# A two-layer encoder on eight cores: in layer 1, the half rows weighted behind their additions, an earlier set of transposes, and every low part made by VectorE

## The chip, the cores and the metric

The kernel runs on the 8 cores of one Trainium2 chip, four cores on each of two dies. Every core runs the same program on its own share of the tokens and needs nothing from the others. A core has a matrix engine (TensorE, PE in the profile), three engines for elementwise work (VectorE or DVE, ScalarE or ACT, GpSimd or POOL), and SyncE (SP), from whose queue nearly all loads are issued. The metric is the time of one execution in device microseconds on the slowest core.

## What is computed

A trunk of two encoder layers and a last RMSNorm, in float32, for two requests of 256 and 512 tokens:

```python
def encoder_layer(x, ...):
    h = rms_norm(x, attn_norm, NORM_EPS)
    proj = h @ w_in
    ...
    o_g = gqa_attention(q_g, k_g, v_g).reshape(B, S, GQA_Q)
    ...
    o_d = diff_attention(q_d[..., 0, :], q_d[..., 1, :], k_d[..., 0, :], k_d[..., 1, :], v_d, lam)
    ...
    x = x + jnp.concatenate([o_g, o_d], axis=-1) @ w_out
    h = rms_norm(x, ffn_norm, NORM_EPS)
    gate, up = jnp.split(h @ w_gate_up, 2, axis=-1)
    return x + (jax.nn.silu(gate) * up) @ w_down
```

The model width is 1024, the feed-forward width 2816. There are 8 grouped query heads and 4 differential heads.

## The kernel before

Each core holds four tiles of 128 tokens and answers for one of them. In layer 0 it computes all four tiles, since their keys and values are needed in layer 1; in layer 1 it computes keys and values of all four, and queries, output projection and feed-forward part of its own tile alone (`NQ = (4, 1)`).

**Products in three parts.** A float32 product is made of three matmuls: every operand is split into a high part, rounded to TensorE's format, and a low part, the rest. `mm3` multiplies high by high, low by high and high by low. The weights come in 184 chunks of 128 x 1024 elements (512 KB), in the order of the list `STREAM`. For each chunk SP issues a load into a raw buffer (L511), ScalarE copies it into the high part `w_hi` (L669), and a subtraction makes the low part `w_lo`: on VectorE (L951), or on GpSimd (L607) for the 19 chunks for which `low_on_pool` says so. Those are two chunks of layer 1's output projection and, in layer 1's feed-forward part, every chunk whose number leaves 3 when divided by 4.

**What frees what.** There are six slots of high and low parts in the feed-forward part. A high part waits until TensorE has used the chunk that had its slot before. A raw buffer is loaded again when its low part is made; SP issues the loads in the order of the stream and so waits for low parts in that order. `SPLIT_AT` sets, for each chunk that TensorE works on, which later chunk is split beside it (up to five ahead); `split_beside` writes those splits into the queues of ScalarE and VectorE.

**Layer 1's output projection and the start of its feed-forward part**, around 750 to 780 us. The projection has two halves of 512 columns with four chunks each: `("out", 1, 0, 0..3)` and `("out", 1, 1, 0..3)`. Behind a half VectorE adds it to the residual row (`add_out`, L1221) and weights this half row with the gain of the norm (`gained_half`, L989). TensorE transposes the weighted half row (L1412), ScalarE and VectorE make the high and low part of the transposed half (`transposed_high`, L705; `transposed_low`, L997), and these are one operand of the gate and up products. The factor of the norm, the inverse root of the mean square, is applied behind the products. TensorE makes the first set of these transposes in the second half of the output projection, behind the chunk that `out_half1` names.

**The feed-forward part of layer 1** takes the 2816 columns in five groups of 512 and one of 256 (`WIDE`): four gate chunks, four up chunks, and with the next group the four chunks of `w_down` (12 in a group; the last group has two gate and two up chunks). In a group TensorE transposes the gated product of the group before (L1694) behind the last gate chunk. That product comes from VectorE (`gate_up`, L1238, the gated row), and its transposed form is split by ScalarE (L845) and VectorE (L1250).

GpSimd has beside its low parts the small steps of the norms; at the end of attention it scales each differential head (`head_rms`, L560, L562, L602), which TensorE then transposes (L1545).

All orders in this stage are written out by hand, engine by engine, in the order in which the code emits them. The engines are tied by semaphores alone.

Of the kernel before, what the change touches and what calls it, by code (L numbers as in the profile page):

```python
# [176 lines left out]
def low_on_pool(n):  # L177

    return STREAM[n] in (("out", 1, 0, 3), ("out", 1, 1, 1)) or STREAM[n][0] in ("wide_gate", "wide_up", "row_down") and n % 4 == 3


# [35 lines left out]
def build(nc, x_seq, w_in, w_out, gqa_q_norm, gqa_k_norm, lam_vectors, sub_gains, gains, w_gate_up, w_down,  # L217
          ident_c, rope_c, laminit_c, y):
    ctx = ExitStack()
    with ctx:  # L220
# [113 lines left out]
        w_lo_done = [Signal("w_lo_done"), Signal("w_lo_done_pool")]  # L334
# [96 lines left out]
        def split_done(n):  # L431

            own = low_on_pool(n)
            return w_lo_done[own].sem, w_lo_done[own].at(0, sum(low_on_pool(m) == own for m in range(n)))
# [113 lines left out]
        def _(pool):  # L548
# [55 lines left out]
            def low(n):  # L604
                pool.wait_ge(w_hi_done.sem, w_hi_done.at(0, n))
                s = SPLIT_SLOT[n]
                pool.tensor_tensor(w_lo[s][:, :], w_raw[RAW_SLOT[n]], w_hi[s][:, :].bitcast(F32),  # L607
                                   ALU.subtract).then_inc(w_lo_done[1].sem, 1)

# [32 lines left out]
            squares_beside = AT[wide_chunks(0)[1]]  # L642
            for n in range(CHUNKS):
                if low_on_pool(n):
                    low(n)
                if n == SPLIT_AT[squares_beside][-1]:
                    row_rms(1, 1, 0)
# [8 lines left out]
        def _(act):  # L656
# [193 lines left out]
            for l in range(L):  # L850
# [46 lines left out]
                else:  # L897
                    split_beside("out", l, 1, 1)
                    split_beside("out", l, 1, 2)
                    transposed_high(l, 1, 0, [0])  # L900
# [45 lines left out]
        def _(dve):  # L946
            def low(n):
# [4 lines left out]
                                  ALU.subtract).then_inc(w_lo_done[0].sem, 1)  # L952

            def split_beside(*chunk):
                for n in SPLIT_AT[AT[chunk]]:
                    if not low_on_pool(n):
                        low(n)
# [300 lines left out]
            for l in range(L):  # L1258
# [45 lines left out]
                for t in range(nq):  # L1304
                    add_out(l, 0, t)
                split_beside("out", l, 1, 0)
# [9 lines left out]
                else:  # L1316
                    gained_half(0)
                    split_beside("out", l, 1, 1)
                    split_beside("out", l, 1, 2)
                    transposed_low(l, 1, 0, [0])  # L1320
                    split_beside("out", l, 1, 3)
                    add_out(l, 1, 0)
                    gained_half(1)

# [57 lines left out]
        def _(pe):  # L1382
# [221 lines left out]
            def out_half1(l, t):  # L1604
# [4 lines left out]
                for i in range(4):  # L1609
# [10 lines left out]
                    if NQ[l] == 1 and i == 2:  # L1620

                        transpose_rows(l, 1, 0, [0])
# [287 lines left out]
```

## Time and profile before

| | |
|---|---|
| time, median of 3 runs | 878.53 us (878.07 to 882.2) |
| span of the profiled execution, slowest core (core 1) | 876.9 us |
| spans of the 8 cores | 871.3 to 876.9 us |
| TensorE busy in the span | 834.5 us, 95% |
| VectorE busy | 534.7 us, 61% |
| ScalarE busy | 404.2 us, 46% |
| GpSimd busy | 141.3 us, 16% |
| low parts on VectorE | 149, mean 1378 ns |

The profiled execution's own span is 876.9 us; the runs' time holds a little more than the span. The shares are means over stages that differ: attention and projections up to 320 us, layer 0's feed-forward part up to 640 us, layer 1 behind it. A matmul's end is modelled, so that a row of 0.39 us may be followed by the next after 0.23 us; how TensorE moves on is read from the starts.

### The profile page before, as it was taken

The numbers are of one execution on the slowest core, as the hardware profiler recorded it, in microseconds if no ns is written. First come the engines' busy times: TensorE is split into PE (matmuls) and PEld (weight loads), VectorE is DVE, ScalarE is ACT, GpSimd is POOL, SyncE is SP. The second block draws the span as 40 slices with busy tenths as digits, with TensorE's granted clock in tenths as the row PEclk, the third lists the DMA queues.
The fourth block names the chain that finished last, engine by engine and source line by source line (L and its number), as shares of the span: only waits on it lengthen the run. The fifth ranks groups of instructions, "written<-read, shape, count | busy, mean of one in ns | idle before, by whom it ended". The sixth has DMA issues, their size and how long they took to land.

```text
span 876.9 us, 12586 instructions; the slowest of 8 cores (871.3 to 876.9 us)
## 1 busy us (share of the span) xinstructions
PE 834.5 (95%) x5046; PEld 686.5 (78%) x5046; DVE 534.7 (61%) x735; ACT 404.2 (46%) x714; POOL 141.3 (16%) x173
## 2 busy tenths in 40 slices
PE   5899999998999999999999999999999998799996
PEld 4788877866788888888888888888888776578775
DVE  5657469899754543343343343343278599689994
ACT  5443329888633522222213213223155548688772
POOL 2132002137411000000000000000011000635551
PEclk9999999999999999999999999999999999999998
DMA  8833220000032733323323323323026506799970
GB/s 203 250 97 100 92 93 6 3 1 2 1 99 69 192 97 96 96 73 120 97 73 120 96 73 120 96 74 118 25 73 195 190 2 205 250 292 334 312 239 24
DMA packets 85580, 102.99 MB, mean 117 GB/s; under 512 B 3473, under 2 KB 53009, under 8 KB 85522
## 3 DMA queue, kind: packets, MB, share of 16 engines
q1 hardware_dynamic: 84944, 100.09, 36.9%
q0 software_dynamic: 576, 2.10, 0.8%
q8 instruction: 40, 0.66, 0.3%
q14 instruction: 18, 0.15, 0.1%
q10 hardware_dynamic: 2, 0.00, 0.0%
HBM read 101.65 MB, written 0.52 MB: 117 GB/s over the span
## 4 chain that ended last, share of the span: by engine, by line
PE 71%; DVE 19%; DMA 2%; ACT 2%; issue 2%; SPq 1%; POOL 1%; DVEq 0%; POOLq 0%; ACTq 0%
PE bank L1385 12%; PE bank L1387 12%; PE bank L1386 12%; PE bank L1634 9%; PE bank L1636 9%; PE bank L1635 9%; DVE w_lo L951 9%; PE bank L1490 3%; DVE neg_max L1141 3%; DMA w_raw<-in_w_in 2%; DVE probT L1162 2%; PE bank L1482 2%; DVE stage L1157 1%; PE bank L1477 1%; PE bank L1429 1%
## 5 line engine op out<-in xcount | busy, mean ns | idle before, releaser
L669 ACT ACTIVATE w_hi<-w_raw 128x1024 fp32r<-128x1024 f32 x161 | 168.4, 1058 | 308.3 <-PE bank L1636 149.9
L951 DVE TENSOR_TENSOR w_lo<-w_raw,w_hi 128x1024 fp32r<-128x1024 f32 x149 | 202.8, 1378 | 160.9 <-ACT w_hi L669 160.2
L1385 PE MATMUL bank<-w_hi,hT 128*128 128x512 f32 (+1 forms) x448 | 172.3, 385 | 2.8 <-ACT stage L744 2.4
L1387 PE MATMUL bank<-w_hi,hT 128*128 128x512 f32 (+1 forms) x448 | 168.3, 376 | 0.0
L1386 PE MATMUL bank<-w_lo,hT 128*128 128x512 f32 (+1 forms) x448 | 168.1, 375 | 0.0
L1634 PE MATMUL bank<-hT,w_hi 128*128 128x512 f32 (+1 forms) x368 | 140.0, 381 | 0.1
L1635 PE MATMUL bank<-hT,w_hi 128*128 128x512 f32 (+1 forms) x368 | 139.8, 380 | 0.0
L1636 PE MATMUL bank<-hT,w_lo 128*128 128x512 f32 (+1 forms) x368 | 139.8, 380 | 0.0
L1385 PEld LDWEIGHTS bank<-w_hi,hT 128*128 128x128 f32 x448 | 86.4, 193 | 19.0 <-ACT stage L744 2.8
L1387 PEld LDWEIGHTS bank<-w_hi,hT 128*128 128x128 f32 x448 | 85.9, 192 | 15.2
L1386 PEld LDWEIGHTS bank<-w_lo,hT 128*128 128x128 f32 x448 | 86.6, 193 | 13.8
L1385 PE MATMUL bank<-w_hi,actT_hi 128*128 128x512 f32 x220 | 85.9, 391 | 0.2 <-DVE actT_lo L1243 0.2
L1387 PE MATMUL bank<-w_hi,actT_lo 128*128 128x512 f32 x220 | 85.6, 389 | 0.0
L1386 PE MATMUL bank<-w_lo,actT_hi 128*128 128x512 f32 x220 | 85.6, 389 | 0.0
L1634 PEld LDWEIGHTS bank<-hT,w_hi 128*128 128x128 f32 x368 | 69.2, 188 | 13.3 <-DVE hT L997 0.4
L1635 PEld LDWEIGHTS bank<-hT,w_hi 128*128 128x128 f32 x368 | 69.2, 188 | 13.2
L1636 PEld LDWEIGHTS bank<-hT,w_lo 128*128 128x128 f32 x368 | 69.2, 188 | 13.1
L560 POOL TENSOR_TENSOR ms<-ss,eps_col 128x1 f32<-128x1 f32 x13 | 2.7, 204 | 411.8 <-ACT junk L686 411.8
L1490 PEld LDWEIGHTS bank<-v,probT 128*128 128x128 f16 x1200 | 51.1, 99 | 15.3 <-issue 6.9
L1490 PE MATMUL bank<-v,probT 128*128 128x64 bf16 (+1 forms) x1200 | 56.7, 203 | 4.7 <-DVE probT L1162 3.8
L1256 DVE TENSOR_TENSOR x<-x,bank 128x512 f32<-128x512 f32 x48 | 32.7, 685 | 44.7 <-PE bank L1387 44.7
L765 ACT ACTIVATE stage<-bank,neg_max 128x512 f32<-128x512 f32 x80 | 54.3, 688 | 8.5 <-DVE neg_max L1141 8.4
(122 smaller groups left out, 1029.0 us busy)
## 6 DMA issues: line engine op xcount, KB each, us to landing
w_raw<-in_w_gate_up SPq DMA_DIRECT2D x75, 512.0 KB, 4.8
w_raw<-in_w_down SPq DMA_DIRECT2D x37, 512.0 KB, 4.8
w_raw<-in_w_in SPq DMA_DIRECT2D x36, 512.0 KB, 4.5
w_raw<-in_w_out SPq DMA_DIRECT2D x13, 512.0 KB, 3.8
stage<-in_w_gate_up SPq DMA_DIRECT2D x7, 512.0 KB, 7.0
x<-in_w_gate_up SPq DMA_DIRECT2D x6, 512.0 KB, 7.0
x<-in_w_down SPq DMA_DIRECT2D x6, 512.0 KB, 9.4
x<-in_x_seq SPq DMA_DIRECT2D x4, 512.0 KB, 8.2
```

What stands on the lines that cost most here:

```text
L669: act.activation(w_hi[SPLIT_SLOT[n]][:, :], w_raw[RAW_SLOT[n]], ACT.Copy).then_inc(w_hi_done.sem, 1)
L765: act.activation(prob[:, b, h, :], bank[:, 2 * b + h, :], ACT.Exp, bias=neg_max[:, b, h:h + 1], accum_out=row_sum[:, e % ROWS, h:h + 1]).t ...
L951: dve.tensor_tensor(w_lo[s][:, :], w_raw[RAW_SLOT[n]], w_hi[s][:, :].bitcast(F32), ALU.subtract).then_inc(w_lo_done[0].sem, 1)
L1141: dve.tensor_reduce(neg_max[:, b, :], bank[:, 2 * b:2 * b + 2, :], AX.X, ALU.max, negate=True).then_inc(max_done.sem, 1)
L1256: dve.tensor_tensor(xs, xs, bank[:, down_bank(g, c, t), :], ALU.add).then_inc(down_added.sem, 1)
L1385: pe.matmul(out, a_hi, b_hi, start=first, stop=False)
L1386: pe.matmul(out, a_hi, b_lo, start=False, stop=False)
L1387: return pe.matmul(out, a_lo, b_hi, start=False, stop=last)
L1490: last = pe.matmul(out, probT[:, b, a, k, :], v[i][:, k, vcol:vcol + width], start=(k, a, i) == terms[0], stop=(k, a, i) == terms[-1])
L1634: pe.matmul(o, hi[:, k, :], a_hi, start=k == 0, stop=False)
L1635: pe.matmul(o, hi[:, k, :], a_lo, start=False, stop=False)
L1636: last = pe.matmul(o, lo[:, k, :], a_hi, start=False, stop=k == KT - 1)
```

## The change

Three things in layer 1:

- `low_on_pool` and the second semaphore go: VectorE makes the low parts of all chunks, GpSimd none. Each now stands where `split_beside` puts it. GpSimd keeps the row's inverse root (`row_rms(1, 1, 0)`).
- `gained_half(0)` stands directly behind `add_out` of the first half, ahead of the splits of the second half's first chunk; `gained_half(1)` directly behind the second addition, ahead of the splits beside chunk 3.
- TensorE makes the first transposes behind chunk 1 of the second half, not behind chunk 2. ScalarE's and VectorE's parts of the transposed half (`transposed_high`, `transposed_low`) move ahead of the splits beside chunk 2.

The core of the diff, from top to bottom: the order of low parts, GpSimd's queue, ScalarE's, VectorE's, TensorE's.

```diff
-def low_on_pool(n):
-    return STREAM[n] in (("out", 1, 0, 3), ("out", 1, 1, 1)) or STREAM[n][0] in ("wide_gate", "wide_up", "row_down") and n % 4 == 3
...
         def split_done(n):
-            own = low_on_pool(n)
-            return w_lo_done[own].sem, w_lo_done[own].at(0, sum(low_on_pool(m) == own for m in range(n)))
+            return w_lo_done.sem, w_lo_done.at(0, n)
...
-            squares_beside = AT[wide_chunks(0)[1]]
-            for n in range(CHUNKS):
-                if low_on_pool(n):
-                    low(n)
-                if n == SPLIT_AT[squares_beside][-1]:
-                    row_rms(1, 1, 0)
+            row_rms(1, 1, 0)
...
                     split_beside("out", l, 1, 1)
+                    transposed_high(l, 1, 0, [0])
                     split_beside("out", l, 1, 2)
-                    transposed_high(l, 1, 0, [0])
                     split_beside("out", l, 1, 3)
...
                 for n in SPLIT_AT[AT[chunk]]:
-                    if not low_on_pool(n):
-                        low(n)
+                    low(n)
...
                 for t in range(nq):
                     add_out(l, 0, t)
+                if nq == 1:
+                    gained_half(0)
                 split_beside("out", l, 1, 0)
...
-                    gained_half(0)
                     split_beside("out", l, 1, 1)
+                    transposed_low(l, 1, 0, [0])
                     split_beside("out", l, 1, 2)
-                    transposed_low(l, 1, 0, [0])
-                    split_beside("out", l, 1, 3)
                     add_out(l, 1, 0)
                     gained_half(1)
+                    split_beside("out", l, 1, 3)
...
-                    if NQ[l] == 1 and i == 2:
+                    if NQ[l] == 1 and i == 1:
                         transpose_rows(l, 1, 0, [0])
```

VectorE's queue from the end of attention to the low part of the first transposed half. `hT` with `sub_gain` is the low part of a mix row, `x<-x,bank` the addition, `stage<-x,gain` the weighting, `hT<-bank,hT` the low part of the transposed half; the numbers are those of the slots. Before:

```order
L1175 SCALAR_TENSOR_TENSOR hT<-bank,sub_gain,hT 128x128 [waits mixT_hi_done] x3
L951 TENSOR_TENSOR w_lo0<-x,w_hi0 128x1024 [waits w_hi_done]
L951 TENSOR_TENSOR w_lo2<-w_raw9,w_hi2 128x1024 [waits w_hi_done]
L1221 TENSOR_TENSOR x<-x,bank 128x512 [waits out_done]
L951 TENSOR_TENSOR w_lo3<-w_raw10,w_hi3 128x1024 [waits w_hi_done]
L951 TENSOR_TENSOR w_lo4<-w_raw11,w_hi4 128x1024 [waits w_hi_done]
L989 TENSOR_TENSOR stage<-x,gain 128x512 [waits gain_loaded1,out_added]
L951 TENSOR_TENSOR w_lo0<-w_raw13,w_hi0 128x1024 [waits w_hi_done]
L951 TENSOR_TENSOR w_lo1<-w_raw14,w_hi1 128x1024 [waits w_hi_done]
L997 TENSOR_TENSOR hT<-bank,hT 128x512 [waits hT_hi_done]
```

In the same place of the changed kernel:

```order
L934 TENSOR_TENSOR w_lo3<-x,w_hi3 128x1024 [waits w_hi_done]
L1157 SCALAR_TENSOR_TENSOR hT<-bank,sub_gain,hT 128x128 [waits mixT_hi_done] x3
L934 TENSOR_TENSOR w_lo0<-x,w_hi0 128x1024 [waits w_hi_done]
L934 TENSOR_TENSOR w_lo1<-x,w_hi1 128x1024 [waits w_hi_done]
L934 TENSOR_TENSOR w_lo2<-w_raw9,w_hi2 128x1024 [waits w_hi_done]
L1203 TENSOR_TENSOR x<-x,bank 128x512 [waits out_done]
L971 TENSOR_TENSOR stage<-x,gain 128x512 [waits gain_loaded1,out_added]
L934 TENSOR_TENSOR w_lo3<-w_raw10,w_hi3 128x1024 [waits w_hi_done]
L934 TENSOR_TENSOR w_lo4<-w_raw11,w_hi4 128x1024 [waits w_hi_done]
L934 TENSOR_TENSOR w_lo5<-w_raw12,w_hi5 128x1024 [waits w_hi_done]
L934 TENSOR_TENSOR w_lo0<-w_raw13,w_hi0 128x1024 [waits w_hi_done]
L979 TENSOR_TENSOR hT<-bank,hT 128x512 [waits hT_hi_done]
```

The weighting moved from behind two low parts to directly behind the addition; three low parts came in (slots 3, 1 and 5), the first of them ahead of three mix rows; and one low part that stood ahead of the transposed half's now stands behind it.

TensorE's queue in the second half of the output projection, where the half row is transposed (`bank<-ident,stage`). Before:

```order
L1385 MATMUL bank<-w_hi2,hT 128x512
L1386 MATMUL bank<-w_lo2,hT 128x512
L1387 MATMUL bank<-w_hi2,hT 128x512
L1412 MATMUL bank<-ident,stage 128x128 [waits hT_lo_done,h_half_ready]
L1412 MATMUL bank<-ident,stage 128x128 x3
L1385 MATMUL bank<-w_hi3,hT 128x512 [waits w_lo_done]
```

In the changed kernel:

```order
L1369 MATMUL bank<-w_lo1,hT 128x512
L1370 MATMUL bank<-w_hi1,hT 128x512
L1395 MATMUL bank<-ident,stage 128x128 [waits hT_lo_done,h_half_ready]
L1395 MATMUL bank<-ident,stage 128x128 x3
L1368 MATMUL bank<-w_hi2,hT 128x512 [waits w_lo_done]
L1369 MATMUL bank<-w_lo2,hT 128x512
```

The four transposes moved from behind the chunk in slot 2 to ahead of it, so that two chunks of the second half stand behind them and not one.

## Rows read from the trace of the kernel before

**Rows 1.** Cores: span in us and mean granted TensorE clock.
```profile
core 1: 876.9 us, clock 0.988
```

**Rows 2.** Core 1's stretches: us, busy PE, PEld, DVE, ACT, POOL; PEclk, DMA, GB/s.
```profile
754.00:757.00 3.00, 2.76 (x7) 2.26 (x8) 1.25 (x2) 2.25 (x3) 2.53 (x2) 0.54 0.03 13
...
767.00:771.00 4.00, 3.75 (x13) 2.52 (x12) 4.00 (x5) 2.60 (x3) 0.52 (x1) 0.61 0.90 223
...
822.00:840.00 18.00, 17.20 (x78) 13.92 (x79) 18.00 (x13) 13.59 (x14) 8.96 (x3) 1.00 0.99 313
...
857.00:863.00 6.00, 5.68 (x33) 5.51 (x34) 4.50 (x6) 3.81 (x5) 0.00 (x0) 0.75 0.00 0
```

**Rows 3.** TensorE's queue: start, us, engine, line, op, out<-in, count, idle before.
```profile
754.24 0.47 PE L1545 MATMUL bank<-ident,mix 128*128 128x128 f32 x1 [1.17 <-POOL mix L602]
...
766.64 0.66 PE L1412 MATMUL bank<-ident,stage 128*128 128x128 f32 x4 [3.69 <-DVE stage L989]
...
769.52 0.79 PE L1385 MATMUL bank<-w_hi,hT 128*128 128x512 f32 x1 [0.25 <-DVE hT L997]
...
776.74 0.39 PE L1385 MATMUL bank<-w_hi,hT 128*128 128x512 f32 x1
...
787.63 0.60 PE L1694 MATMUL bank<-ident,gated 128*128 128x128 f32 x4
...
804.78 0.66 PE L1694 MATMUL bank<-ident,gated 128*128 128x128 f32 x4 [0.18 <-DVE gated L1238]
...
822.31 0.66 PE L1694 MATMUL bank<-ident,gated 128*128 128x128 f32 x4 [0.49 <-DVE gated L1238]
...
839.83 0.66 PE L1694 MATMUL bank<-ident,gated 128*128 128x128 f32 x4 [0.49 <-DVE gated L1238]
...
857.32 1.12 PE L1694 MATMUL bank<-ident,gated 128*128 128x128 f32 x4 [3.04 <-DVE gated L1238]
```

**Rows 4.** VectorE's queue in order of time, same columns.
```profile
758.47 2.50 DVE L951 TENSOR_TENSOR w_lo<-w_raw,w_hi 128x1024 fp32r<-128x1024 f32 x1 [0.85 <-ACT w_hi L669]
760.88 0.68 DVE L1221 TENSOR_TENSOR x<-x,bank 128x512 f32<-128x512 f32 x1
...
766.51 2.35 DVE L951 TENSOR_TENSOR w_lo<-w_raw,w_hi 128x1024 fp32r<-128x1024 f32 x2
...
821.51 0.74 DVE L1238 SCALAR_TENSOR_TENSOR gated<-bank,rstd,silu 128x512 f32<-128x512 f32 x1
```

**Rows 5.** GpSimd's queue in order of time, same columns.
```profile
751.49 0.61 POOL L602 TENSOR_SCALAR mix<-mix,orstd 128x128 f32<-128x128 f32 x1
752.65 0.19 POOL L560 TENSOR_TENSOR oms<-oss,eps_row 128x1 f32<-128x1 f32 x1 [0.55 <-ACT junk L786]
...
754.16 2.37 POOL L607 TENSOR_TENSOR w_lo<-x,w_hi 128x1024 fp32r<-128x1024 f32 x1
757.09 2.79 POOL L607 TENSOR_TENSOR w_lo<-x,w_hi 128x1024 fp32r<-128x1024 f32 x1 [0.56 <-ACT w_hi L669]
```

**Rows 6.** Low parts by tile: duration ns min/median/max, first and last start us.
```profile
L607 POOL TENSOR_TENSOR w_lo<-w_raw,w_hi x12: 2588/2818/3307, 762.0 to 852.9; 128x1024 fp32r<-128x1024 f32 x12
...
L951 DVE TENSOR_TENSOR w_lo<-w_raw,w_hi x36: 1209/1215/3433, 758.5 to 857.2; 128x1024 fp32r<-128x1024 f32 x36
```

**Rows 7.** ScalarE's queue in order of time, same columns as group 3.
```profile
750.47 1.06 ACT L669 ACTIVATE w_hi<-x 128x1024 fp32r<-128x1024 f32 x1
...
755.02 1.99 ACT L669 ACTIVATE w_hi<-x 128x1024 fp32r<-128x1024 f32 x2
...
851.78 2.22 ACT L669 ACTIVATE w_hi<-w_raw 128x1024 fp32r<-128x1024 f32 x2 [0.58 <-PE bank L1387]
```

**Rows 8.** Who SP's queue waited for from 720 us on: us, times, longest.
```profile
SPq L511 <- POOL w_lo L607: 26.1, 8, 12.9
```

**Rows 9.** SP's queue in order of time around 835 us.
```profile
834.80 1.39 SPq L511 DMA_DIRECT2D w_raw<-in_w_down  x2
```

**Rows 10.** The same loads: count, KB each, median us from issue to landing.
```profile
w_raw<-in_w_down SPq DMA_DIRECT2D x2, 512.0 KB, 10.9
```

More of the change, by code:

```diff
@@ L333, in build @@
         w_hi_done = Signal("w_hi_done")
-        w_lo_done = [Signal("w_lo_done"), Signal("w_lo_done_pool")]
+        w_lo_done = Signal("w_lo_done")
         w_used = Signal("w_used")
@@ L602, in head_rms @@
                 pool.tensor_scalar(mix[:, s, :], mix[:, s, :], orstd[:, c], None, ALU.mult).then_inc(mix_diff.sem, 1)
[L604 to L608, printed above, removed]
             pool.wait_ge(pool_consts.sem, 3)
@@ L951, in low @@
                 dve.tensor_tensor(w_lo[s][:, :], w_raw[RAW_SLOT[n]], w_hi[s][:, :].bitcast(F32),
-                                  ALU.subtract).then_inc(w_lo_done[0].sem, 1)
+                                  ALU.subtract).then_inc(w_lo_done.sem, 1)
             def split_beside(*chunk):
                 for n in SPLIT_AT[AT[chunk]]:
-                    if not low_on_pool(n):
-                        low(n)
+                    low(n)
             def normed_row(l, m, t):
```

## The prediction

> **What bounds the kernel now.** I read the cores first, then the stretches of the slowest core, then TensorE's queue in order of time with what each of its waits ended on, and last the queues of the engines that it waits for. Core 1 ends last, after 876.9 us [rows 1]; the median of the runs is 878.53 us, so 1.6 us lie outside the span, and I carry every saving over one to one. The change touches what runs from 750 us on. There the reader is to see TensorE waiting in five places [rows 3]: 3.69 us before the transposes at 766.64 us, 0.18 us before those at 804.78, 0.49 us before those at 822.31 and 839.83 each, and 3.04 us before those at 857.32. Every one of these waits ends on VectorE, with the weighted half row (L989) or the gated row (L1238). Behind the two long ones TensorE's clock falls to half: the granted clock is 0.61 in the stretch from 767 us and 0.75 in the one from 857 us [rows 2].
>
> VectorE is busy for 18.00 of 18 us in the stretch from 822 us [rows 2], but not with work of its own. A low part takes 1.21 us when nothing is beside it [rows 6], and two in a row take 2.35, so the next one follows after 1.14 us [rows 4]. The low part that began at 758.47 took 2.50 us. GpSimd had begun one at 757.09 that took 2.79 and so ended at 759.88; VectorE's ended 1.09 us after that [rows 4, 5]. Read so, a low part on VectorE stands still until GpSimd's is finished, and then needs its usual time; the longest took 3.43 us [rows 6]. GpSimd's 2.6 to 3.3 us per low part [rows 6] therefore save VectorE 1.14 us and can cost it up to 2.2.
>
> **What the change removes, adds and moves.** GpSimd loses 19 low parts, 17 of the feed-forward part and 2 of the output projection; VectorE gets them at 1.14 us each. A group of 12 chunks then costs VectorE 12 x 1.14 us and two pieces of some 0.65 us (the gated row's instruction shows 0.74 [rows 4]), 15.0 us in all. TensorE's sets of transposes stand at 787.63 and 804.78 us, 17.15 us apart, with a wait of 0.18 [rows 3]: 16.97 us of its own. TensorE is then the longer one by 2 us a group. The gated row is ready before it is asked for: a high part, a low part and the row itself, some 3.5 us behind the last release, against four chunks, 5.5 us, until TensorE comes for it.
>
> Term 1, the half row, in order of time. The low part of chunk 3 now stands on VectorE between two mix rows. ScalarE's high part for it begins at 750.47 and takes 1.06 us [rows 7], so it can begin at 751.55. There GpSimd scales the mix, from 751.49 for 0.61 us, and its next step is at 752.65 [rows 5]. They block one another: the low part runs from 752.1 to 753.2, and GpSimd's step waits 0.55 us. This chain releases TensorE at 754.24 [rows 3], so attention ends 0.5 us later (bounds: 0, if they miss each other, and 1.1, a whole low part; I take 0.5, as the rows put it). The next low part then starts at 756.6 (now 755.02 + 1.06 [rows 7], and 0.5). From there VectorE has seven low parts, one addition, one weighting and the low part of the transposed row ahead of TensorE's first gate matmul: 7 x 1.14 + 3 x 0.60 = 9.8 us (the addition of 760.88 ended 0.60 us before the next began, its length being 0.68 [rows 4]), so 766.5 with the signal. The weighting stands right behind its addition and ends near 761.4, and TensorE reaches the transposes, a chunk earlier than now, near 761.6: the wait of 3.69 us goes. What is late next is the low part of the transposed row. TensorE has finished the second half's last chunk at about 764.9 and waits 1.6 us for it, and starts the gate at 766.5 instead of 769.52 [rows 3]. From 769.52 to 776.74, where the other half of the row is first used, TensorE takes 7.22 us now [rows 3]; at full clock these 24 matmuls and one set of transposes are 24 x 0.227 + 0.6 = 6.0 us (0.227 is (16.97 - 0.6) / 72). The second half of the row reaches TensorE about 0.4 us late by the same count of VectorE's queue. That makes 772.9 instead of 776.74, 3.8 us. Whether the clock stays up through a wait of 1.6 us is open: with a wait of 1.17 us before 754.24 and shorter ones ahead of it, it was at 0.54 in the stretch from 754 us [rows 2, 3]. A fall costs at most the 1.2 us that it costs now (7.22 - 6.0). I take half of that: term 1 is 3.2 us, between 2.0 and 4.3.
>
> Term 2, the groups. The next sets of transposes follow after 17.53 and 17.52 us [rows 3]; at 16.97 us the three groups give back 0.18 + 0.56 + 0.55 = 1.3 us, and 0 at worst.
>
> Term 3, the last group, has two short gate chunks ahead of its transposes, so less cover. The wait that ends at 857.32 [rows 3] holds a high part on ScalarE (from 851.78, so done at 852.84 [rows 7]), a low part, here blocked by GpSimd, and the gated row. Unblocked it is 852.84 + 0.1 + 1.2 + 0.7 + 0.2 = 855.0, 2.3 us sooner, and some 0.8 us of wait stay. Without a long wait the clock need not fall: 0.75 over 6 us [rows 2] is 3 us at half clock, 0.3 of them in the wait, and half of the rest, 1.3 us, is lost. I take 1.2. Term 3 is 3.5 us, between 1.5 and 3.6.
>
> Three edits cost nothing. One semaphore for all low parts: VectorE makes them in the order in which TensorE and the loads wait. The second weighting goes ahead of a low part that TensorE wants 5 us later. GpSimd's rms step waits for the sum of squares alone. The cover that I lean on is SP's queue of loads. Each waits for the low part that frees its buffer; for GpSimd's they waited 26.1 us, once 12.9 [rows 8], until the one that ended at 754.16 + 2.37 = 756.5 [rows 5], which now ends at 753.2. Their pace cannot rise, with the transfers 0.99 busy in the stretch from 822 us [rows 2]. The two loads issued from 834.80 on [rows 9] land 10.9 us later [rows 10], by 846.6 at the latest, and ScalarE reads them from 851.78 on [rows 7], with some 6 us of lead. Terms 1 and 2 eat 4.5 of it, the earlier issue gives back up to 3.3. The loads stay hidden.
>
> The sum is 3.2 + 1.3 + 3.5 = 8.0 us: 876.9 - 8.0 = 868.9 us of span, and **870.5 us** as a run's time.
>
> **A rule that speaks against the change.** For an engine without a gap, as VectorE is in that stretch, the Trainium skill (Perfetto Trace Analysis, Optimizing Scalar/DVE Operations) says that handing some of its work to ScalarE or even GpSimd may make sense; it adds that GpSimd and VectorE share a read port, so that a move between these two might not help. By its first half the change would come out as rival (a) below, by its second half as the forecast. The rows side with the second half: 1.21 us alone, up to 3.43 beside GpSimd.
>
> **The rivals.** (a) VectorE really is full: the low parts keep the mean that they have now. A group takes 17.5 us, less 1.3 for the two other pieces, over 9 low parts: 1.8 us each. Seventeen more at 1.14 us at least are 19 us: **898 us**, slower. It decides from a mean of (17.5 - 1.3) / 12 = 1.35 us on. Against it stands 1.14 us wherever GpSimd is idle. (b) The half row's wait only moves: the low part of the transposed row, behind seven low parts, holds TensorE for more than 3 us, the clock falls there and again in the last group, and the clash at the end of attention costs 1.1. Terms of 1.0 + 1.3 + 2.3: **873.9 us**. For it: in my own count VectorE's queue has no gap in this piece. (c) The loads become the end. If the earlier issue gives nothing back, the lead is 1.5 us at its least, and a pace lower by 3% (50 loads of some 1.65 us, 2.5 us in all) makes it a wait of 1 to 2 us: **872 us**. For it: 0.99 busy. (d) That the change does not do what it says is excluded: the order of the queues shows both moves.
>
> **How the numbers follow.** Forecast 0.68, (c) 0.11, (b) 0.15, (a) 0.04, other 0.02. The range reaches from 867.6 us (terms of 4.3 + 1.3 + 3.6, and 1.7 us of cover that I left at nothing, such as gaps between matmuls that no row counts as a wait) to 874.0 us (rival b). About what a measurement of this kernel can tell from no change is 0.5%, 4.4 us, so faster means below 874.1: the forecast, (c) and over half of (b), 0.88. Same is 0.08, slower 0.04.
>
> **What would show it.** Right: no low part on GpSimd; VectorE's at 1.21 us throughout, with gaps in the middle of the feed-forward part; no wait of TensorE on the weighted half row, and 1 to 2 us on the low part of the transposed row; transposes 17.0 us apart; under 1 us before the last but one set. The prediction is wrong if low parts take over 1.35 us with GpSimd idle, if ScalarE waits for loads, or if the clock is at half for long between 764 and 772 us.

## The result, and the profile after

The changed kernel took 869.27 us (the profiled run) and 868.66 us, against a median of 878.36 us over four runs of the kernel before. Two further runs, at 937 and 943 us, had one die at a granted clock of 0.87 to 0.91 and are left out, as such runs are below (the kernel before had them too, at 972 and 979 us beside e1 and e5); with them the median of the four is 903.26 us. So the change took 9.4 us off, where 8.0 were forecast. The recorded ratio is 0.9864, 95% interval 0.9821 to 0.9908. The two times above stand to the median of before as 0.9893, inside that interval, and a later repetition has 0.9889 (e14, below): 1.1% is what both agree on, and 1.4% is not shown.

The slowest core is core 4 now; it ended 113.1 us after its last transposes of the mix (867.4 - 754.30), the slowest core of before 122.7 us after them (876.9 - 754.24, [rows 1, 3]). TensorE's queue, core 4, as start, us, engine, line, operation, out<-in, count, idle time before and what ended it; L1528 is the mix (L1545 before), L1395 the half rows (L1412), L1368 the first matmul of a product (L1385), L1677 the gated rows (L1694).

```profile
754.30 0.48 PE L1528 MATMUL bank<-ident,mix 128*128 128x128 f32 x1 [1.18 <-POOL mix L596]
...
761.55 0.60 PE L1395 MATMUL bank<-ident,stage 128*128 128x128 f32 x4
...
766.28 0.50 PE L1368 MATMUL bank<-w_hi,hT 128*128 128x512 f32 x1 [1.38 <-DVE hT L979]
...
772.74 0.50 PE L1368 MATMUL bank<-w_hi,hT 128*128 128x512 f32 x1 [0.24 <-DVE hT L979]
...
783.76 0.60 PE L1677 MATMUL bank<-ident,gated 128*128 128x128 f32 x4
...
800.55 0.60 PE L1677 MATMUL bank<-ident,gated 128*128 128x128 f32 x4
...
817.37 0.60 PE L1677 MATMUL bank<-ident,gated 128*128 128x128 f32 x4
...
834.16 0.60 PE L1677 MATMUL bank<-ident,gated 128*128 128x128 f32 x4
...
849.11 0.66 PE L1677 MATMUL bank<-ident,gated 128*128 128x128 f32 x4 [0.55 <-DVE gated L1220]
```

They answer to [rows 3]. The 3.69 us ahead of the half row are gone, and 1.38 us stand ahead of the first gate matmul instead. The gated sets of the groups follow at 16.79, 16.82 and 16.79 us without a wait (before 17.15, 17.53 and 17.52), the last after 14.95 us (before 17.49). Measured from the last mix transposes, the first gated set stands at 29.46 us, before at 33.39; over the eight cores it is 29.2 to 29.5, before 33.4 to 34.1.

VectorE's low parts on core 4, by tile: shortest, median and longest in ns.

```profile
L934 DVE TENSOR_TENSOR w_lo<-w_raw,w_hi x48: 1215/1224/1227, 758.5 to 849.0; 128x1024 fp32r<-128x1024 f32 x48
L934 DVE TENSOR_TENSOR w_lo<-x,w_hi x15: 1215/1224/1226, 751.1 to 853.8; 128x1024 fp32r<-128x1024 f32 x15
```

The longest is 1.23 us, where it was 3.43 [rows 6]. The stretches of core 4 (us, busy PE, PEld, DVE, ACT, POOL, granted clock, DMA share, GB/s) answer to [rows 2]:

```profile
763.00:767.00 4.00, 2.62 (x12) 1.86 (x11) 4.00 (x5) 3.28 (x4) 0.00 (x0) 1.00 1.02 319
767.00:771.00 4.00, 4.00 (x22) 3.28 (x21) 3.96 (x6) 2.29 (x3) 0.00 (x0) 1.00 1.00 318
...
805.00:822.00 17.00, 17.00 (x79) 14.07 (x78) 15.86 (x16) 13.81 (x16) 0.00 (x0) 1.00 1.01 333
...
849.00:855.00 6.00, 5.89 (x40) 5.43 (x41) 5.42 (x7) 3.98 (x5) 0.00 (x0) 1.00 0.00 1
```

TensorE is busy for all of the 17 us from 805 us on, VectorE for 15.86. The clock stays at 1.00 through the 1.38 us of wait and in the last group.

### The profile page after: what moved, and what is told of

It reads as the page before. It is cut to its first block, busy times and chain, and to the rows that moved or that the text cites. A ratio compares the mean times of both kernels' runs of the same rounds, so it can differ in the third digit from the quotient of the medians.

```text
span 867.4 us, 12586 instructions; the slowest of 8 cores (860.6 to 867.4 us)
## 1 busy us (share of the span) xinstructions
PE 830.6 (96%) x5046; PEld 685.0 (79%) x5046; DVE 526.3 (61%) x754; ACT 404.1 (47%) x714; POOL 90.3 (10%) x154
## 4 chain that ended last, share of the span: by engine, by line
PE 79%; DVE 11%; DMA 2%; ACT 2%; issue 2%; SPq 2%; POOL 1%; DVEq 0%; POOLq 0%; ACTq 0%
PE bank L1368 14%; PE bank L1370 14%; PE bank L1369 14%; PE bank L1617 9%; PE bank L1619 9%; PE bank L1618 9%; PE bank L1473 3%; DVE neg_max L1123 2%; DMA w_raw<-in_w_in 2%; PE bank L1465 2%; DVE probT L1144 2%; DVE w_lo L934 2%; PE bank L1460 2%; DVE stage L1139 1%; PE bank L1412 1%
## 5 line engine op out<-in xcount | busy, mean ns | idle before, releaser
L934 DVE TENSOR_TENSOR w_lo<-w_raw,w_hi 128x1024 fp32r<-128x1024 f32 x161 | 194.6, 1224 | 158.7 <-ACT w_hi L652 156.7
L1368 PE MATMUL bank<-w_hi,hT 128*128 128x512 f32 (+1 forms) x448 | 171.0, 382 | 2.8 <-DVE hT L979 2.0
L1368 PEld LDWEIGHTS bank<-w_hi,hT 128*128 128x128 f32 x448 | 85.7, 191 | 18.7 <-DVE hT L979 3.0
L1368 PE MATMUL bank<-w_hi,actT_hi 128*128 128x512 f32 x220 | 85.9, 391 | 0.2 <-DVE actT_lo L1225 0.2
L1619 PEld LDWEIGHTS bank<-hT,w_lo 128*128 128x128 f32 x368 | 69.2, 188 | 13.2
L1123 DVE TENSOR_REDUCE neg_max<-bank 128x2 f32<-128x1024 f32 x40 | 48.4, 1214 | 0.9 <-PE bank L1460 0.9
```

The lines of the kernel that those rows point to most:

```text
L934: dve.tensor_tensor(w_lo[s][:, :], w_raw[RAW_SLOT[n]], w_hi[s][:, :].bitcast(F32), ALU.subtract).then_inc(w_lo_done.sem, 1)
L1123: dve.tensor_reduce(neg_max[:, b, :], bank[:, 2 * b:2 * b + 2, :], AX.X, ALU.max, negate=True).then_inc(max_done.sem, 1)
L1368: pe.matmul(out, a_hi, b_hi, start=first, stop=False)
L1619: last = pe.matmul(o, lo[:, k, :], a_hi, start=False, stop=k == KT - 1)
```

## The experiments

Ratios are against the kernel before on the same chip, with their 95% interval. Cores reach this stage at different times (the last mix transposes in the rows below begin between 747.87 and 754.30 us), so stretches of one core are compared, not times between cores.

**The two halves of the change.** e1 puts the order of before back and leaves all low parts on VectorE; e2 takes the new order alone, with GpSimd's 19 low parts.

```diff
 e1: changed kernel, VectorE (ScalarE and TensorE likewise)
-                if nq == 1:
-                    gained_half(0)
                 split_beside("out", l, 1, 0)
...
+                    gained_half(0)
                     split_beside("out", l, 1, 1)
+                    split_beside("out", l, 1, 2)
                     transposed_low(l, 1, 0, [0])
-                    split_beside("out", l, 1, 2)
+                    split_beside("out", l, 1, 3)
                     add_out(l, 1, 0)
                     gained_half(1)
-                    split_beside("out", l, 1, 3)
```

> The changed kernel with the half row's weighting, transposes and their two copies put back to where they stand in the kernel before; VectorE still makes every low part. My theory: the wait for the half row was mostly VectorE held up by GpSimd, so most of term 1 comes without the new order. Counted in the changed kernel's queue, the weighting then follows three low parts (3 x 1.14 us) after the addition that ends at 760.35, is done near 764.5, the transposes wait about 1.6 us, and the first gate matmul starts about 1.1 us later than the 766.28 of the changed kernel: about 870.1 us. Rival: the order is what took the 3.69 us wait away, so it comes back whole and brings the fall of the clock with it: 872 to 873 us. Terms 2 and 3 (transposes 16.8 us apart, under 1 us of wait ahead of the last group's transposes) are the same in both.

> The kernel before with the new order alone: the weighting behind its addition, the transposes behind chunk 1; GpSimd keeps its 19 low parts. My theory: the low parts that GpSimd's hold up still stand ahead of the low part of the transposed row, so the first gate matmul moves from 769.52 to no earlier than 768.5, and groups and last group stay as they are (17.5 us apart, 3 us of wait at the end): 877 to 878.5 us, hardly less than before. Rival: the order alone brings term 1: the gate starts near 766.5 and the run takes about 875 us.

e1 has 0.9917 (0.9883 to 0.9952), with a median of 870.45 us, as my theory had it; e2 has 1.0034 (0.9999 to 1.0069), no gain, with its lowest runs at 878.8 us, a little over what was expected. TensorE's queue of e1, core 1, then of e2, core 4:

```profile
754.27 0.48 PE L1527 MATMUL bank<-ident,mix 128*128 128x128 f32 x1 [1.18 <-POOL mix L596]
764.38 0.66 PE L1394 MATMUL bank<-ident,stage 128*128 128x128 f32 x4 [1.37 <-DVE stage L971]
767.25 0.50 PE L1367 MATMUL bank<-w_hi,hT 128*128 128x512 f32 x1 [0.82 <-DVE hT L979]
...
784.21 0.60 PE L1676 MATMUL bank<-ident,gated 128*128 128x128 f32 x4
```

```profile
752.63 0.33 PE L1546 MATMUL bank<-ident,mix 128*128 128x128 f32 x1 [1.18 <-POOL mix L602]
760.73 0.66 PE L1413 MATMUL bank<-ident,stage 128*128 128x128 f32 x4 [0.62 <-DVE stage L989]
764.07 0.50 PE L1386 MATMUL bank<-w_hi,hT 128*128 128x512 f32 x1 [1.29 <-DVE w_lo L951]
766.94 0.50 PE L1386 MATMUL bank<-w_hi,hT 128*128 128x512 f32 x1 [1.21 <-DVE hT L997]
```

From the last mix transposes the gate begins after 12.98 us in e1, 11.98 in the changed kernel, 14.31 in e2 and 15.28 before. The order is worth 1.0 us there by both pairs, the low parts 2.3; at the first gated set e1 stands only 0.48 us behind the changed kernel (29.94 against 29.46). In e2 the transposes do come earlier, but TensorE then waits for a held-up VectorE in each of the three rows behind the mix. e2's first gated set stands 32.40 us behind the mix, 1.0 us sooner than before, which its run times don't show, and its last two full gated sets stand 17.49 us apart with 3.05 us of wait, as before. The rival of e1, that the order carries term 1, falls.

**What on GpSimd holds VectorE up.** e3, e4 and e10 add work to GpSimd at its 17 old places in the feed-forward part; no other engine waits for its result. It reads and writes SBUF, the on-chip memory that holds the weights and their parts. (The signals by which GpSimd orders its own pieces are left out of the cut.)

```diff
+            for n in range(AT["wide_gate", 0, 0], CHUNKS):
+                if n % 4 == 3:
+                    pool.wait_ge(w_hi_done.sem, w_hi_done.at(0, n))
+                    pool.tensor_tensor(spare[:, :], gain[:, 0, :], gain[:, 1, :], ALU.subtract)   # e3
+                    pool.memset(spare[:, :].bitcast(F32), 0.0)                              # e4, twice
+                    pool.tensor_scalar(spare[:, :], gain[:, 0, :], 2.0, None, ALU.mult)     # e10, twice
```

> The changed kernel, and GpSimd subtracts one fixed 128x1024 tile of SBUF from another into a spare tile at the 17 points of the feed-forward part at which it made low parts before; nothing waits for these results. My theory: two SBUF reads of GpSimd hold VectorE's two-input instruction up until they are finished. VectorE now has 12 low parts a group at 1.14 us and two pieces, 15.0 us, and gets three stalls of 1.1 to 2.2 us, up to 21.6 us against TensorE's 16.8: transposes 17.5 to 21.6 us apart, single low parts of 2.5 to 3.4 us, 875 to 890 us for the run. Rival: it was the order in which TensorE received GpSimd's low parts, 2.6 to 3.3 us each, that cost the time, not a stall of VectorE: VectorE's low parts stay at 1.21 us and the time at 869 us.

> The changed kernel, and GpSimd fills a spare 128x1024 tile twice with zeros (it writes SBUF and reads none of it) at the same 17 points. If only reads of GpSimd hold VectorE up, low parts stay at 1.21 to 1.25 us and the time at 869 us. If any work of GpSimd on SBUF does, low parts beside it take over 2 us, transposes stand over 17 us apart and the time comes to the side of the run with reads, 873 us or more.

> The changed kernel, and GpSimd doubles one fixed 128x1024 tile of SBUF into a spare tile, twice at each of the 17 points; so it reads one input and writes one. If any read of GpSimd holds VectorE's two-input instruction up, low parts of over 2 us appear, the transposes stand over 17 us apart and the run takes 872 to 890 us. Rival: only two-input instructions of GpSimd do, and a one-input one is at most held up itself, as its scaling of the mix was (1.69 in place of 0.61 us): low parts stay at 1.21 to 1.25 us and the run at 869 us.

VectorE's low parts by tile in e3 (core 4), e4 (core 4) and e10 (core 2):

```profile
L948 DVE TENSOR_TENSOR w_lo<-w_raw,w_hi x47: 1207/1214/3433, 756.9 to 869.0; 128x1024 fp32r<-128x1024 f32 x47
```

```profile
L950 DVE TENSOR_TENSOR w_lo<-w_raw,w_hi x48: 1215/1222/1227, 755.4 to 846.1; 128x1024 fp32r<-128x1024 f32 x48
```

```profile
L952 DVE TENSOR_TENSOR w_lo<-w_raw,w_hi x47: 1207/1218/2055, 760.5 to 864.9; 128x1024 fp32r<-128x1024 f32 x47
```

e3 has the same longest low part as the kernel before, 3.43 us, though no result of GpSimd is wanted by anyone. Its gated sets stand 20.92 us apart, within what was expected, but the run takes 897.6 us (1.0201, 1.0186 to 1.0216), above the 875 to 890 expected: on core 4 the way from the mix to the first gated set takes 35.00 us, 5.5 more than in the changed kernel, and the last set follows after 20.90, 5.95 more. With memsets nothing changes: 869.1 us, 0.9897 (0.9866 to 0.9928). One input is enough to hold VectorE up: e10 takes 885.9 us (1.0071, 1.0046 to 1.0096), its low parts up to 2.06 us. VectorE's side matters too: its low part of the transposed gated row has one input in SBUF and one in PSUM, the memory of TensorE's results, and in e3 it took 0.68 us at 788.69, inside GpSimd's subtraction (787.74, 3.29 us), and never more than 0.69. Of the cause that leaves one thing, GpSimd reading SBUF beside a VectorE instruction with two inputs there. The Trainium skill (SBUF — State Buffer, Who interferes with whom) says that a VectorE instruction with two SBUF inputs contends with a GpSimd instruction that reads SBUF and not with one that only writes it; all three runs agree.

**The end of attention.** e7 moves VectorE's low part of chunk 3 behind the last row of the mix.

```diff
-                    if e == steps(l) + (0 if l else 2):
+                    if l == 0 and e == steps(l) + 2:
                         split_beside("out", l, 0, 0)
                     attention_step(l, e)
+                if l:
+                    split_beside("out", l, 0, 0)
```

> The changed kernel with VectorE's low part of chunk 3 behind the last row of the mix, not between two of them. My theory: GpSimd's scaling of the mix at 751 us, 1.69 us long, was held up 1.08 us by that low part; it comes back to 0.61 us and the last three sets of mix transposes stand 1.5 us apart (in the changed kernel 2.55 and 1.51). But the low part then stands in the queue that sets the first gate matmul: the wait there grows from 1.4 to 2.2 to 2.6 us and the run stays at 869 us within 0.4. Rival: the end of attention carries over in full, the wait ahead of the gate stays below 1.6 us, and the run takes 868.1 us.

GpSimd's queue of the changed kernel (core 4), VectorE's low part beside it, and TensorE's last three mix transposes there (the third at 754.30, above) and in e7 (core 0):

```profile
751.05 1.69 POOL L596 TENSOR_SCALAR mix<-mix,orstd 128x128 f32<-128x128 f32 x1
...
753.64 0.60 POOL L596 TENSOR_SCALAR mix<-mix,orstd 128x128 f32<-128x128 f32 x1
```

```profile
751.12 1.22 DVE L934 TENSOR_TENSOR w_lo<-x,w_hi 128x1024 fp32r<-128x1024 f32 x1 [1.16 <-ACT w_hi L652]
```

```profile
750.24 0.30 PE L1528 MATMUL bank<-ident,mix 128*128 128x128 f32 x1 [0.67 <-issue]
752.79 0.33 PE L1528 MATMUL bank<-ident,mix 128*128 128x128 f32 x1 [1.14 <-POOL mix L596]
```

```profile
744.27 0.30 PE L1530 MATMUL bank<-ident,mix 128*128 128x128 f32 x1 [0.67 <-issue]
746.39 0.30 PE L1530 MATMUL bank<-ident,mix 128*128 128x128 f32 x1 [0.67 <-POOL mix L596]
747.87 0.33 PE L1530 MATMUL bank<-ident,mix 128*128 128x128 f32 x1 [1.18 <-POOL mix L596]
...
760.05 0.50 PE L1370 MATMUL bank<-w_hi,hT 128*128 128x512 f32 x1 [1.74 <-DVE hT L979]
...
777.53 0.60 PE L1679 MATMUL bank<-ident,gated 128*128 128x128 f32 x4
```

The first two of these mix transposes now stand 2.55 us apart in the changed kernel and 2.12 in e7, the next pair 1.51 and 1.48: the clash costs 0.46 us. In e7 the scaling of 745.08 takes 0.61 us; the 1.69 us are 1.08 more, and slack takes the rest. The wait ahead of the gate grows from 1.38 to 1.74 us, less than the 2.2 to 2.6 expected. From the first of the three to the first gated set it takes 33.52 us in the changed kernel and 33.26 in e7. So 0.26 us are won, and the one run at full clock, 868.63 us, can't tell that from nothing.

**The last group.** e9 gives GpSimd the low parts of chunks 175, 179 and 183, e13 those of 123 to 171 (every fourth) and not the last three.

```diff
 def low_on_pool(n):     # of the kernel before; the new order is in both
-    return STREAM[n] in (("out", 1, 0, 3), ("out", 1, 1, 1)) or STREAM[n][0] in ("wide_gate", "wide_up", "row_down") and n % 4 == 3
+    return n in (175, 179, 183)                    # e9
+    return 123 <= n <= 171 and n % 4 == 3          # e13
```

> The changed kernel with three low parts given back to GpSimd: chunks 175, 179 and 183, of the last group and the last down projection; the new order and all other low parts on VectorE stay. My theory: term 3 is local, one low part of VectorE held up ahead of the last gated row, with the fall of the clock behind it. The sets of transposes stay 16.8 us apart up to the fourth, the fifth follows after 17.5 in place of 14.9 us with about 3 us of wait, and from there to the last matmul it takes 13.1 in place of 11.6: 4.1 us more, 873 us. Rival: the last wait of the kernel before was VectorE's backlog from all 17 low parts of GpSimd; with three, VectorE has the slack to take the stall, the wait stays under 1.5 us and the run within 1 us of the changed kernel.

> The counterpart of the run with three low parts on GpSimd, which kept its last group at 14.2 us: now GpSimd makes the 13 low parts of chunks 123 to 171 and VectorE those of the last group (175, 179, 183) as in the changed kernel; the new order stays. If the last wait of the kernel before was VectorE's lateness, carried in from groups in which it is the slower engine, the sets of gated transposes stand 17.5 us apart again up to the fourth, and the fifth follows after 15.5 to 17.0 us with 1.5 to 2.5 us of wait although no low part near it is on GpSimd; run 873 to 875 us. If term 3 is local, as the prediction had it, the fifth set follows after 14.9 us with 0.8 us of wait, and the run takes 871.5 us.

The gated sets of e9 and of e13, both core 4:

```profile
831.54 0.60 PE L1695 MATMUL bank<-ident,gated 128*128 128x128 f32 x4
...
845.78 0.60 PE L1695 MATMUL bank<-ident,gated 128*128 128x128 f32 x4
```

```profile
815.28 0.66 PE L1695 MATMUL bank<-ident,gated 128*128 128x128 f32 x4 [0.49 <-DVE gated L1238]
...
832.81 0.66 PE L1695 MATMUL bank<-ident,gated 128*128 128x128 f32 x4 [0.47 <-DVE gated L1238]
...
848.17 0.65 PE L1695 MATMUL bank<-ident,gated 128*128 128x128 f32 x4 [0.91 <-DVE gated L1238]
```

My theory of e9 fell. With the last three on GpSimd the last set follows after 14.24 us with no wait at all, 0.71 us sooner than in the changed kernel, and the runs take 866.05 and 867.77 us (0.9854, 0.9804 to 0.9903). With the earlier ones on GpSimd the groups are back at 17.53 us, and the last set follows after 15.36 us: 0.41 us more than in the changed kernel, less than the 15.5 to 17.0 that pure lateness was expected to cost; the run takes 872.57 us (873 to 875 expected). All eight cores agree within 0.03 us: 17.48 to 17.50 before, 14.93 to 14.96 in the changed kernel, 14.22 to 14.24 in e9, 15.36 to 15.37 in e13. The 2.54 us of the last group (17.49 to 14.95) therefore needed both: a VectorE that came late out of the groups, and low parts held up again while it was late. VectorE's last low parts ahead of the gated row, the gated row, and GpSimd's low part of chunk 179, before (core 1) and in e9 (core 4):

```profile
850.94 5.66 DVE L951 TENSOR_TENSOR w_lo<-w_raw,w_hi 128x1024 fp32r<-128x1024 f32 x3
```

```profile
852.92 2.60 POOL L607 TENSOR_TENSOR w_lo<-w_raw,w_hi 128x1024 fp32r<-128x1024 f32 x1 [2.98 <-ACT w_hi L669]
```

```profile
840.18 4.45 DVE L951 TENSOR_TENSOR w_lo<-w_raw,w_hi 128x1024 fp32r<-128x1024 f32 x3 [1.33 <-ACT w_hi L669]
844.55 0.74 DVE L1238 SCALAR_TENSOR_TENSOR gated<-bank,rstd,silu 128x512 f32<-128x512 f32 x1
```

```profile
844.58 2.40 POOL L607 TENSOR_TENSOR w_lo<-w_raw,w_hi 128x1024 fp32r<-128x1024 f32 x1 [3.31 <-ACT w_hi L669]
```

Before, VectorE began these three 2.46 us after ScalarE's high part for the first was done (848.48), and GpSimd's low part fell onto the last of them. In e9 it began them 0.03 us after that high part (840.15) and was at the gated row when GpSimd began.

**Further orders.** e5 puts fewer low parts ahead of the transposed half rows, e6 puts the gated row ahead of the low part beside the next chunk. e8 is both and e7, with one more low part moved; e11 is e8 again. e12 is e5 and e6, and e15 is e12 again, beside e14, the changed kernel once more.

```diff
 e5, VectorE (ScalarE likewise; both take the second half's part one to two chunks earlier, not shown)
-                split_beside("out", l, 1, 0)
...
-                    split_beside("out", l, 1, 1)
+                    low(117)
+                    low(118)
                     transposed_low(l, 1, 0, [0])
-                    split_beside("out", l, 1, 2)
+                    low(119)
                     add_out(l, 1, 0)
                     gained_half(1)
-                    split_beside("out", l, 1, 3)
+                    for n in range(120, 123):
+                        low(n)
 e6, VectorE
+                            if q and i == 0:
+                                gate_up(l, q - 1, (q - 1) % 2, WIDE[q - 1][1])
                             split_beside(*chunk)
...
-                            if q and i == 0:
-                                gate_up(l, q - 1, (q - 1) % 2, WIDE[q - 1][1])
```

> The changed kernel with fewer low parts ahead of the transposed half rows: on VectorE two in place of four ahead of the first half's low part (and the second addition behind one more), on both engines the copies of the second half one to two chunks earlier. My theory: TensorE's wait of 1.38 us ahead of the first gate matmul is VectorE's queue and nothing else, so it goes, with the 0.24 us ahead of the second half: from the last transposes of the mix to the first set of gated transposes 1.6 us less (27.9 in place of 29.5), the groups stay 16.8 us apart, about 867.4 us. Rival: the loads, which in the changed kernel are issued only 2.7 to 3.0 us ahead of what ScalarE needs at the end, become the end: ScalarE waits for them in the last two groups and the gain there is smaller, 868.5 us or more.

> The changed kernel with the gated row ahead of the low part that stands beside the first chunk of the next group. My theory: the 0.55 to 0.83 us that are left ahead of the last group's transposes are one low part of VectorE ahead of the gated row, so they go: from the fourth to the fifth set of transposes 14.4 us in place of 14.9, some 868.5 us. Rival: the row then waits for ScalarE's sigmoid product, and the wait stays, at 869 us.

> All three orders together, with the low part of the fourth chunk of the output projection behind the weighting of the first half row. Expected from the parts: 1.6 + 0.5 + 0.8 = 2.9 us less than the changed kernel, 866.1 us, 0.986 of the kernel before. Rival: the loads become the end, ScalarE waits for them, and it stays at 867.5 us or more.

The runs of e5, e6, e7 and e8 were on a chip that granted a clock of 0.81 over the feed-forward part on many cores. The kernel before took 884.2 us there, e5 0.9952 of it (0.9936 to 0.9969), e6 0.9942 (0.9924 to 0.9960); the readings of e5 to e7 are from cores at 1.00. e5, a core at 0.81 (core 0) and one at 1.00 (core 6), columns as for the stretches above:

```profile
765.00:850.00 85.00, 85.00 (x334) 70.73 (x333) 72.27 (x66) 63.74 (x67) 2.44 (x2) 0.81 0.92 299
```

```profile
765.00:850.00 85.00, 84.46 (x406) 70.51 (x405) 80.84 (x75) 70.01 (x76) 2.61 (x2) 1.00 0.95 307
```

TensorE's queue of e5 (core 6) and of e6 (core 4):

```profile
753.46 0.33 PE L1532 MATMUL bank<-ident,mix 128*128 128x128 f32 x1 [1.18 <-POOL mix L596]
...
780.41 0.60 PE L1681 MATMUL bank<-ident,gated 128*128 128x128 f32 x4
```

```profile
829.83 0.60 PE L1677 MATMUL bank<-ident,gated 128*128 128x128 f32 x4
...
844.07 0.60 PE L1677 MATMUL bank<-ident,gated 128*128 128x128 f32 x4
```

e5 has no wait ahead of the gate any more and reaches the first gated set 26.95 us after the mix, 2.5 us sooner than the changed kernel (1.6 expected). This core's clock was also up behind the mix, 1.00 from 755 to 757 us where the changed kernel's core 4 has 0.50. Over the eight cores of e12, which has the same order, the stretch takes 26.95 us where the clock was 1.00 in the 4 us behind the mix and 28.12 where it was 0.50, so the order is worth 1.1 us at least (against the shortest 29.21 of the changed kernel), and part of the 2.5 is the clock's. e6 has the last set after 14.24 us, 0.71 sooner (0.5 expected). e8 came to 0.9942 (0.9927 to 0.9957) at that clock, which does not tell its orders from the clock, so it was run again.

> The kernel with all three orders once more, in runs without the lowered clock that lay over the feed-forward part of its first runs. The half row's order gave 2.2 us on the undisturbed cores of its own run and the gated row's 0.7; the end of attention gave 0.47 us ahead of the last transposes of the mix but up to 0.4 of it back ahead of the gate. So 866 us, 2.9 to 3.3 us less than the changed kernel, 0.986 of the kernel before; 866.5 us and more would say that VectorE's queue at the start of the feed-forward part is full again.

> The changed kernel with the half row's and the gated row's orders, and the low part of chunk 3 left between the rows of the mix. From the two runs apart: 2.2 + 0.7 = 2.9 us less than the changed kernel, 866.1 us. Rival: with TensorE 2.2 us earlier, the loads are late for the last groups; ScalarE waits for them and the gated row's 0.7 us is lost, 866.8 us or more.

> The changed kernel, unaltered, once more, beside the next kernel and the kernel before on one chip. If the two runs of 937 and 943 us belong to the chip at that hour, most runs come out at 867 to 870 us and the median with them; if the changed kernel itself brings such runs on, about half of the runs are above 930 us while the kernel before has none. Either way the undisturbed runs should be 869 us, 9.4 us under the kernel before.

> The kernel with the half row's and the gated row's orders once more, now beside the changed kernel on the same chip. From the stretches of the traces 2.9 us less than the changed kernel: 866.1 us if that is 869. If it is not below the changed kernel by 1.5 us at least, what the trace gains inside the core is lost between the end of its span and the run's time.

e11 has a median of 865.4 us (0.9845, 0.9811 to 0.9879), e12 865.2 us (0.9863, 0.9813 to 0.9912). On one chip e14 has a median of 870.4 us (0.9889, 0.9860 to 0.9917) and e15 867.5 us (0.9855, 0.9830 to 0.9880). e15 is the lower by 2.9 us, as expected, with intervals that still overlap, so it beats the kernel before for certain and the changed kernel most likely. e15 also shows what is next. ScalarE's waits from 765 us on (us, times, longest), first in the changed kernel, core 4, then in e15, core 0:

```profile
ACT w_hi L652 <- PE bank L1370: 11.2, 32, 1.7
```

```profile
ACT w_hi L652 <- DMA w_raw<-in_w_gate_up: 2.2, 3, 1.6
ACT w_hi L652 <- DMA w_raw<-in_w_down: 1.6, 3, 1.0
```

In the changed kernel ScalarE's high parts wait for TensorE's buffers, not for loads (in e14 one core of eight waited once, 0.6 us). In e15 they wait for loads on every core. On core 0 the last gated set then follows after 15.47 us (831.48 to 846.95) in place of e6's 14.24; on the seven others it follows after 14.22 to 14.66, so most of that waiting is still covered.

## Why the prediction came out as it did

- **The bound.** That VectorE was not full but held up is shown by e3 and e4: two inputs read on GpSimd with the result thrown away lengthen low parts to 3.43 us, writes alone do not. Rival (a) fell: a low part costs 1.22 us throughout, and VectorE is busy for 15.86 of 17 us. By the second half of the rule in the Trainium skill (Perfetto Trace Analysis, Optimizing Scalar/DVE Operations) moving work between these two might not help; e1 shows that moving it back helped by 0.8%.
- **Term 1**, 3.2 forecast, 3.5 measured: 33.39 - 29.46 = 3.93, less 0.46 at the end of attention. The gate began at 766.28 (766.5 forecast) after 1.38 us of wait (1.6), the second half at 772.74 (772.9). The clock, left open and put at half of 1.2 us, did not fall. The clash had the right price and the wrong victim: the prediction let VectorE's low part wait for GpSimd, but the low part kept its 1.22 us and GpSimd's step took 1.69. Rival (b) did not come about.
- **Term 2**, 1.3 forecast, 1.8 measured (52.20 - 50.40 over the three groups). TensorE's own time was mis-sized: 16.8 us a group, not 16.97, and 1.8 lies above the 0 to 1.3 that the prediction gave this term. The idle time in [rows 3] starts at the modelled end of a matmul, so the printed 0.18 us was too little to take off from 17.15.
- **Term 3**, 3.5 forecast, 3.8 measured: the last full set follows 2.54 us sooner (17.49 to 14.95), and from there to the end of the span it takes 18.3 us in place of 19.6, 1.3 less (867.4 - 849.11, 876.9 - 857.32). That lies above the 1.5 to 3.6 given. The clock part was sized right: 1.00 stands where 0.75 stood. But here is the step that failed, the account of the wait that ends at 857.32 as ScalarE's high part (done at 852.84), "a low part, here blocked by GpSimd, and the gated row". The low part of that high part was GpSimd's own, begun at 852.92; VectorE stood at the low parts of earlier chunks, which it had begun 2.46 us late. e9 gives GpSimd its low parts of the last group back, and there is no wait. The prediction counted from the end of ScalarE's high part, as if VectorE were free by then; it was late out of the groups, and e13 shows that the lateness alone is not enough either: 0.41 of the 2.54 us. That the size came out is luck in part: the change took both causes away, and the rows from which it was read held both.
- **The sum.** 3.5 + 1.8 + 3.8 = 9.1 us by the trace, 9.4 by the runs, 8.0 forecast. Term 2 gave 0.5 us more, terms 1 and 3 0.3 each; the 0.6 us of clock that term 1 counted as lost were not.
- **The loads**, rival (c), stayed hidden. The prediction left 1.5 to 4.8 us of lead (6, less 4.5, and up to 3.3 back). Of the two loads that it followed, the first was issued at 834.80 before, took 10.6 us to land and was read at 851.78, 6.4 us of lead. Now it was issued at 833.21, took 10.0 us and was read at 846.08, 2.9 us: ScalarE came 5.7 us sooner where 4.5 were counted, and 2.2 came back. The last three loads, behind these two, took 10.9, 12.9 and 13.2 us and landed 2.9 to 4.6 us before they were read.

SP's queue for these last three, their landing (count, KB, median us), and ScalarE's reading of the first two, all core 4 of the changed kernel:

```profile
834.77 2.34 SPq L505 DMA_DIRECT2D x<-in_w_down  x3
```

```profile
x<-in_w_down SPq DMA_DIRECT2D x3, 512.0 KB, 12.9
```

```profile
850.30 2.06 ACT L652 ACTIVATE w_hi<-x 128x1024 fp32r<-128x1024 f32 x2
```

e15 shows how near rival (c) was: some 3 us further, ScalarE waits for loads, and on one core of eight TensorE waits with it.

## What to carry to other kernels

Look at how one instruction's time spreads (1.21 to 3.43 us here) before calling an engine full: an engine that is busy all the time may be standing still. Before two engines share a job, ask what each reads while the other runs; work handed from VectorE to GpSimd can cost more time on VectorE than it takes off. And where a wait is explained by the one instruction ahead of it, ask how late its engine already was: that is told by a run that gives back only that instruction.

## What was not expected of the hardware

GpSimd's one-input scaling (128x128) was itself held up by VectorE's low part, 1.69 us in place of 0.61, though it began 0.07 us ahead of it (751.05 against 751.12; starts on GpSimd are rough as well). In e10 the reverse: a low part beside one-input work on GpSimd took 2.06 us, and it ended (786.95) before the GpSimd instruction that began just ahead of it (787.61, though spans on GpSimd are rough). No low part of e10 on that core took more than 2.06 us, though none of GpSimd's 34 instructions beside them took less than 2.77. The Trainium skill (SBUF — State Buffer, Who interferes with whom) calls the ports that the two engines share an exclusive lock; e10's rows do not show a lock held to the end of GpSimd's instruction, while the 3.43 us beside two inputs would fit one.

```profile
784.82 2.79 POOL L641 TENSOR_SCALAR spare<-gain 128x1024 fp32r<-128x1024 f32 x1 [0.15 <-ACT w_hi L670]
784.89 2.06 DVE L952 TENSOR_TENSOR w_lo<-x,w_hi 128x1024 fp32r<-128x1024 f32 x1
```

On one chip the granted clock was 0.81 over the feed-forward part with TensorE busy for 85.00 of 85 us (e5, above). There one kernel came to 0.9942 (e8), which elsewhere came to 0.9845 (e11): its median was 878.9 in place of 865.4 us, 13.5 more, and that of the kernel before 884.2 in place of 879.4, 4.8 more. Read so, a kernel in which TensorE never waits pays a lower clock in full, and one with waits only in part; that is argued from these two pairs, and no run tests it by itself.
